# One fused decoder of five blocks on one core: the pre-norm's mean squares move from ScalarE to one-pass statistics on VectorE, and the row of norm factors moves ahead of the third weight tile

**Profiler page.** One profiled execution on the slowest core, in us unless ns is written; L12 is line 12 of the kernel. 1 busy time (PEld: TensorE's weight loads), 2 busy tenths in 40 slices (PEclk: granted clock), 3 DMA queues, 4 the chain that ended last, 5 costly groups with the idle time before them and its releaser, 6 DMA issues.

```text
span 2372.7 us, 43379 instructions
## 1 busy us (share of the span) xinstructions
PE 2203.7 (93%) x16013; PEld 2022.3 (85%) x16013; DVE 1533.3 (65%) x2397; ACT 1060.2 (45%) x1520; POOL 501.5 (21%) x536
## 2 busy tenths in 40 slices
PE   5999989999999968899989999899999999588999
PEld 5998779979899767699789977898799998358999
DVE  5874868846588477588478657686455456826553
ACT  4334555534555345555343345554533334324343
POOL 1220005500044057044012100153033000000330
PEclk9999999999999989899999999999999999558999
DMA  4555035564455532255545540455455563003554
GB/s 148 192 177 191 23 131 179 183 203 149 164 169 190 186 110 70 97 168 187 186 147 189 178 158 28 143 187 184 152 169 167 177 194 99 1 0 107 184 183 146
DMA packets 299750, 349.72 MB, mean 147 GB/s; under 512 B 7479, under 2 KB 254925, under 8 KB 299662
## 3 DMA queue, kind: packets, MB, share of 16 engines
q1 hardware_dynamic: 297940, 346.55, 44.9%
q10 hardware_dynamic: 1466, 1.80, 0.2%
q0 software_dynamic: 256, 0.17, 0.0%
HBM read 345.82 MB, written 2.68 MB: 147 GB/s over the span
## 4 chain that ended last, share of the span: by engine, by line
PE 81%; DVE 8%; ACT 6%; issue 3%; DMA 1%; SPq 0%; POOL 0%; DVEq 0%; ACTq 0%; POOLq 0%
PE ps L1962 23%; PE ps L1964 23%; PE ps L1963 23%; DVE w_lo L1452 3%; ACT w_hi L1068 3%; PE ps L2275 2%; PE ps L2243 1%; PE ps L2219 1%; PE ps L2230 1%; DVE res L1559 1%; DVE scaled_out L1553 1%; PE ps L913 1%; PE ps L1992 1%; ACT L646 1%; PE ps L906 1%
## 5 line engine op out<-in xcount | busy, mean ns | idle before, releaser
L1452 DVE TENSOR_TENSOR w_lo<-raw,w_hi 128x2048 fp32r<-128x2048 f32 (+2 forms) x328 | 746.2, 2275 | 543.9 <-ACT w_hi L1068 543.9
L1962 PE MATMUL ps<-a_hi,w_hi 128*128 128x256 f32 (+1 forms) x3352 | 965.6, 288 | 35.9 <-DVE w_lo L1452 12.9
L1963 PE MATMUL ps<-a_lo,w_hi 128*128 128x256 f32 (+1 forms) x3352 | 958.0, 286 | 0.0
L1964 PE MATMUL ps<-a_hi,w_lo 128*128 128x256 f32 (+1 forms) x3352 | 957.5, 286 | 0.0
L1068 ACT CAST w_hi<-raw 128x2048 fp32r<-128x2048 f32 (+2 forms) x328 | 613.4, 1870 | 623.2 <-PE ps L1964 595.3
L1962 PEld LDWEIGHTS ps<-a_hi,w_hi 128*128 128x128 f32 x3352 | 646.1, 193 | 41.0 <-DVE w_lo L1452 20.5
L1964 PEld LDWEIGHTS ps<-a_hi,w_lo 128*128 128x128 f32 x3352 | 646.2, 193 | 0.0
L1963 PEld LDWEIGHTS ps<-a_lo,w_hi 128*128 128x128 f32 x3352 | 643.6, 192 | 0.1
L1881 POOL TENSOR_TENSOR hs<-sg,cv 128x256 f32<-128x256 f32 x88 | 65.3, 742 | 681.0 <-DVE cv L1721 681.0
L1888 POOL CAST hid_hi<-hs 128x256 f32 (+3 forms) x132 | 143.9, 1090 | 286.5 <-DVE hs L1767 272.2
L1962 PE MATMUL ps<-w_hi,hid_hi 128*128 128x512 f32 x480 | 190.8, 397 | 9.2 <-DVE w_lo L1452 8.9
(11 more groups left out here) (262 smaller groups left out, 2541.8 us busy)
## 6 DMA issues: line engine op xcount, KB each, us to landing
raw<-in_ffn_w_in_dram SPq DMA_DIRECT2D x88, 1024.0 KB, 5.1
raw<-in_attn_w_qkv_dram SPq DMA_DIRECT2D x72, 1024.0 KB, 5.0
raw<-in_ffn_w_out_dram SPq DMA_DIRECT2D x32, 1024.0 KB, 5.0
raw<-in_ffn_w_gate_dram SPq DMA_DIRECT2D x22, 1024.0 KB, 5.3
raw<-in_ffn_w_up_dram SPq DMA_DIRECT2D x22, 1024.0 KB, 5.3
raw<-in_ffn_w_down_dram SPq DMA_DIRECT2D x16, 896.0 KB, 4.7
raw<-in_ffn_w_out_dram SPq DMA_DIRECT2D x16, 768.0 KB, 4.4
raw<-in_sc_w_in_dram SPq DMA_DIRECT2D x12, 1024.0 KB, 5.2
```

Of the source, the lines that this page charges most:

```text
L1452: dve.tensor_tensor(slab_view(w_lo, ph, j, j % 2), slab_view(raw, ph, j, j % 2), slab_view(w_hi, ph, j, j % 2).bitcast(F32), ALU.subtract) ...
L1962: pe.matmul(o, wh, xh, start=start, stop=False)
L1963: pe.matmul(o, wh, xl, start=False, stop=False)
L1964: return pe.matmul(o, wl, xh, start=False, stop=stop)
```

**Timings so far.**

- median of 3 runs: 2373.27 us (2373.18 to 2373.66)
- profiled execution, its own time: 2374.57 us
- its span, on which the profile's times stand: 2372.7 us
- granted TensorE clock, mean: 0.947
- PE busy: 2203.7 us (93%)
- DVE busy: 1533.3 us (65%)
- ACT busy: 1060.2 us (45%)
- POOL busy: 501.5 us (21%)
- the chain that ended last, by engine: PE 81%, DVE 8%, ACT 6%, issue 3%, DMA 1%
- HBM read: 345.82 MB, 147 GB/s over the span

**Reference program.**

```python
def rms_norm(x, g):
    xf = x.astype(jnp.float32)
    y = xf * lax.rsqrt(jnp.mean(xf * xf, axis=-1, keepdims=True) + EPS_RMS)
    return (y * g.astype(jnp.float32)).astype(x.dtype)

def conv_ffn(x, w_in, w_conv, w_out):
    u = causal_dwconv(x @ w_in, w_conv)
    g, v = jnp.split(u, 2, axis=-1)
    return (jax.nn.silu(g) * v) @ w_out

for i in range(DEPTH):                       # 4 layers
    a = rms_norm(h, mix_norm_pre[i])
    m = mixer(a)                             # attention, short conv, conformer conv, attention
    h = h + rms_norm(m, mix_norm_post[i])
    f = conv_ffn(rms_norm(h, ffn_norm_pre[i]), ffn_w_in[i], ffn_w_conv[i], ffn_w_out[i])
    h = h + rms_norm(f, ffn_norm_post[i])
```

**Change tried.**

- DVE takes one-pass statistics (count, mean, variance) of the four chunks of `h`, one after each of the first four `a_lo`; after the fifth `a_lo` it joins them to mean and variance and forms mean squared plus variance, the mean square.
- ACT's four squares with their sums, and its small bias step, go. Its root of both columns at once stands between the seventh and the eighth `a_hi`, behind a wait for DVE.
- DVE's reciprocal and its two diagonals stand between the seventh and the eighth `a_lo`.
- PE's row of factors stands ahead of the second slab's tiles instead of behind the third tile, except in the norm with 272 tokens, where it stays.
- ACT's table load, `w_hi` of slab (1, 0) and row copy keep their order, as does DVE's `w_lo` of slab (1, 0) ahead of the drains.

```diff
--- before.py
+++ after.py
@@ -407,6 +407,8 @@
         lexp = small[:, 18:20]
         sub08 = small[:, 20:21]
         rcol, rcol8 = small[:, 44:47], small[:, 48:51]
+        hstat = sb("hstat", [P, 30])
+        hms = hstat[:, 28:30]
         osum, obias, ostd, orstd = cols1[:, 0:4], cols1[:, 4:6], cols1[:, 6:8], cols1[:, 8:10]
         hsum, hbias, hstd, rtok = cols1[:, 10:15], cols1[:, 15:17], cols1[:, 17:20], cols1[:, 20:23]
         relb = small[0:BUCKETS + 1, 32:40]
@@ -441,8 +443,8 @@
         scaled, rcol_done, rcol_ready, square_ready = (
             sem("scaled"), sem("rcol_done"), sem("rcol_ready"), sem("square_ready"))
         post_std, post_rstd, out_scaled, turned = sem("post_std"), sem("post_rstd"), sem("out_scaled"), sem("turned")
-        hsq_ready, hbias_ready, hstd_ready, rtok_ready = (
-            sem("hsq_ready"), sem("hbias_ready"), sem("hstd_ready"), sem("rtok_ready"))
+        hsq_ready, hst_ready, hag_ready, hms_ready, hstd_ready, rtok_ready = (
+            sem("hsq_ready"), sem("hst_ready"), sem("hag_ready"), sem("hms_ready"), sem("hstd_ready"), sem("rtok_ready"))
         spread_ready, row_done, row_ready = sem("spread_ready"), sem("row_done"), sem("row_ready")
         gain_landed, bias_row_landed, meta_landed = sem("gain_landed"), sem("bias_row_landed"), sem("meta_landed")
         tap_ready, silu_ready, hid_mul, hid_hi_ready, hid_ready = (
@@ -1103,30 +1105,16 @@
                         act.activation(o, src, ACT.Copy, scale=g).then_inc(ahi_ready, 1)
                         if w == TW:
                             act.copy(h[:, k, :], turned_h(k, w)).then_inc(hT_ready, 1)
+                        if k == KD - 2:
+                            act.wait_ge(hms_ready, 2 * B["tok"] + 2)
+                            act.activation(hstd[:, 0:2], hms, ACT.Sqrt, bias=eps_rms).then_inc(hstd_ready, 1)
                     if n and ph.prior in gaps:
                         split_hi(ph.dense, 0, 1)
-                    for c in range(4):
-                        if n:
-                            act.wait_ge(h_ready, 4 * (B["post"] - 1) + 2 * (c % 2) + c // 2 + 1)
-                        else:
-                            act.wait_ge(x_landed, 32)
-                        if c >= 2:
-                            act.wait_ge(hsq_ready, 4 * B["tok"] + c - 1)
-                        act.activation(square_out[:, c % 2, :], h_chunk(c), ACT.Square, accum_out=hsum[:, c:c + 1]
-                                       ).then_inc(hsq_ready, 1)
                     if w == TW:
                         act.wait_ge(meta_landed, 16)
-                        act.wait_ge(hsq_ready, 4 * B["tok"] + 4)
                         act.activation(square_out[0:META].rearrange("p a c -> p (a c)"), m_stage[:], ACT.Square, accum_out=hsum[0:META, 4:5]
                                        ).then_inc(hsq_ready, 1)
-                    act.wait_ge(hsq_ready, 4 * B["tok"] + 4)
-                    act.activation(hbias, hsum[:, 0:2], ACT.Identity, scale=1.0 / D, bias=eps_rms).then_inc(hbias_ready, 1)
-                    act.wait_ge(hbias_ready, B["tok"] + 1)
-                    for t in range(2):
-                        act.activation(hstd[:, t:t + 1], hsum[:, 2 + t:3 + t], ACT.Sqrt, bias=hbias[:, t:t + 1],
-                                       scale=1.0 / D).then_inc(hstd_ready, 1)
-                    if w == TW:
-                        act.wait_ge(hsq_ready, 4 * B["tok"] + 5)
+                        act.wait_ge(hsq_ready, 1)
                         act.activation(hstd[0:META, 2:3], hsum[0:META, 4:5], ACT.Sqrt, bias=eps_rms[0:META], scale=1.0 / D
                                        ).then_inc(hstd_ready, 1)
                     if ph.follows in TABLES:
@@ -1521,22 +1509,54 @@
 
                 if ph.kind == "prenorm":
                     n, w = B["pre"], ph.w
+
+                    def moments(c):
+
+                        at = 12 * (c % 2) + 6 * (c // 2)
+                        dve.bn_stats(hstat[:, at:at + 6], h_chunk(c)).then_inc(hst_ready, 1)
+
+                    def mean_square(t):
+
+                        dve.wait_ge(hst_ready, 4 * B["tok"] + 4)
+                        dve.bn_aggr(hstat[:, 24 + 2 * t:26 + 2 * t], hstat[:, 12 * t:12 * t + 12]).then_inc(hag_ready, 1)
+
+                    def mean_square_end(t):
+                        dve.wait_ge(hag_ready, 2 * B["tok"] + 2)
+                        mean = hstat[:, 24 + 2 * t:25 + 2 * t]
+                        dve.scalar_tensor_tensor(out=hms[:, t:t + 1], in0=mean, scalar=mean, in1=hstat[:, 25 + 2 * t:26 + 2 * t],
+                                                 op0=ALU.mult, op1=ALU.add).then_inc(hms_ready, 1)
+
                     for k in range(KD):
                         a_low(ph, k)
+                        if ph.before is not None:
+                            continue
+                        if k == 0 and n:
+                            dve.wait_ge(h_ready, 4 * B["post"])
+                        if k == 0 and not n:
+                            dve.wait_ge(x_landed, 32)
+                        if k < 4:
+                            moments(k)
+                        if k == 4:
+                            mean_square(0)
+                            mean_square(1)
+                            mean_square_end(0)
+                            mean_square_end(1)
+                        if k == KD - 2:
+                            dve.wait_ge(hstd_ready, B["tok"] + 1)
+                            dve.reciprocal(rtok[:, 0:2], hstd[:, 0:2]).then_inc(rtok_ready, 1)
+                            dve.wait_ge(rtok_ready, B["tok"] + 1)
+                            for t in range(2):
+                                op = dve.tensor_scalar(spread[:, t, :], ident[:], rtok[:, t:t + 1], None, ALU.mult)
+                            if w != TW:
+                                op.then_inc(spread_ready, 1)
                     if n:
                         split_lo(ph.dense, 0, 1)
                     if ph.before is None:
-                        dve.wait_ge(hstd_ready, 2 * B["tok"] + 2)
-                        dve.reciprocal(rtok[:, 0:2], hstd[:, 0:2]).then_inc(rtok_ready, 1)
-                        dve.wait_ge(rtok_ready, B["tok"] + 1)
-                        for t in range(2):
-                            op = dve.tensor_scalar(spread[:, t, :], ident[:], rtok[:, t:t + 1], None, ALU.mult)
                         if w == TW:
-                            dve.wait_ge(hstd_ready, 2 * B["tok"] + 3)
+                            dve.wait_ge(hstd_ready, B["tok"] + 2)
                             link(dve.reciprocal(rtok[0:META, 2:3], hstd[0:META, 2:3]))
                             op = dve.tensor_scalar(spread[0:META, 2, 0:META], ident[0:META, 0:META], rtok[0:META, 2:3], None,
-                                                   ALU.mult)
-                        op.then_inc(spread_ready, 1)
+                                                   ALU.mult).then_inc(spread_ready, 1)
                         split_lo(ph.dense, 1, 0)
                         dve.wait_ge(row_ready, B["tok"] + 1)
                     else:
@@ -2068,9 +2088,11 @@
                                      a_hi[:, k, 0:w], a_lo[:, k, 0:w], k == 0, k == KD - 1)
                         mm.then_inc(tile_done, 1)
 
+                    if tok and w != TW:
+                        spread_row()
                     slab_split(ph, 0, 1)
                     tile(0, 2)
-                    if tok:
+                    if tok and w == TW:
                         spread_row()
                     tile(0, 3)
                     with pe.Fori(1, ph.n) as i:
```

**After the run.** Run time went down by 1.2%.

The changed kernel took 2342.18 us (median of 4 runs, 2339.91 to 2346.89) against 2373.22 us before (2368.3 to 2373.66). The ratio is 0.9877, 95% interval 0.9863 to 0.9891: 31 us faster, where 12.5 us had been forecast. The profiled execution took 2342.96 us, with a span of 2340.8 us.

A forecast was written before the change was run, and what follows sets the result against it. PE's two idle gaps behind each of nine norms were taken as the cost: -14.0 - 3 + 5.5 = -11.5, about 1 us more from conformer and SwiGLU norms, so 2373.3 - 12.5 = 2360.8 us, range 2354 to 2368.

The forecast's parts named there:

- The direction: Whole kernel: faster by over 0.2% at chance 0.87, within 0.2% at 0.09, slower at 0.04.
- the path: Norms: four squares leave ACT, so `w_hi` of slab (1, 0) and all that hangs on it come about 2.4 us earlier.
- The waits for banks: PE's waits for its first bank, 8.4 us at four FFN norms, 5.6 at two attention norms: nearly all 14.0 gone.
- The clock: PE over the whole kernel: fewer gaps may also keep the clock up a little; no size given.
- The joining, the root and the diagonals: Last `a_lo` and second slab's `w_lo` delayed: 0.5 us charged in each of nine norms, one more at the first, 5.5.
- The row of factors in the first gap: PE's first gap behind the norm: the row costs nothing there, saving 0.36 us in each of eight norms, about 3.
- The statistics on DVE: DVE's four statistics of 0.68 us fit its idle time among the first four `a_lo`, at no charge.
- Shorter waits of the conformer and SwiGLU norms: Conformer and SwiGLU norms: shorter waits add about 1 us of gain.

**Why the prediction was wrong.**

The direction and the path were right; the time came out 31 us lower, not 12.5 us, because the clock was priced at nothing. Of the 31.9 us by which the span fell, 17.2 us were PE's idle time, where 12.5 us had been forecast, and 14.7 us were faster matmuls, where nothing had been.

**Main cause.** ScalarE reached the `w_hi` of slab (1, 0) about 3.3 us earlier (measured at the first FFN), since four squares (0.62 us each), a small step and two roots had gone from ahead of it. DVE's drains wait behind that slab's `w_lo`, so PE's waits for its banks behind the six norms ahead of an FFN or attention, 2.0 to 3.6 us each, went from 14.0 us in all to 0.5 us. With them went the stretches at 1.2 GHz that had come at or behind each of the six. These six norms account for about 25 of the 31.9 us. Over the kernel PE's idle time fell by 17.2 us and its busy time, for the same work, by 14.7 us; about 10 us of the latter lie in these six stretches. Adding ScalarE work back shows both parts: with four squares back the kernel took 2349.64 us, with waits of about 1.5 us at four of the norms and none of the six stretches; with five, 2369.61 us, with waits of 2.1 to 3.1 us and all six stretches. That is the time of the kernel before (2369.59 us beside it).

**The waits for banks, 14.0 us taken as gone.** Right: 13.5 us went. The `w_hi` came 3.3 us earlier where 2.4 us had been reckoned, as the forecast counted the squares alone, without the small step and the roots.

**The clock, named and given no number.** This is the step that failed. The forecast said that fewer gaps "may also keep the clock up a little" and left it out of its sum. It measured 14.7 us of PE's busy time, of which about 10 us lie in the stretches behind the six waits. The row was there to be read in the trace of the kernel before: behind a wait that ended at 657.00, PE was busy for the full 4 us of 658 to 662 at a granted clock of 0.59, and did 23 matmuls where it does 36 at full clock. Half of 3.4 us at half clock is 1.7 us a norm, on top of the 2.0 us of the wait. Two runs of the kernel before with useless matmuls in these waits show the wait as the cause of the stretch: with 15 of them in each (1.7 us) the six stretches went and the kernel took 2365.07 us, against 2370.74 us without; with 5 (0.6 us), waits of 1.4 us were left at four norms, and none of these four had its stretch. By the Trainium skill, TensorE: Matmul & The Clock Gate, section "HAM oscillation — how this bites in real kernels", half of the time at half clock is lost. As an estimate by that section, the 42 us less at 1.2 GHz (250.6 against 208.2 us) would make 21 us. The busy time shows less, 14.7 us, as PE is not busy in all of the half-clock time: in the kernel before it was busy for 64.66 us of the 95 us from 2030 to 2125, all at half clock.

**The joining, the root and the diagonals, charged at 5.5 us.** The second term that was mis-sized: they cost about 0.3 us. The eighth `a_lo` had slack at PE. The waits for `a_lo` rose only from 6.9 to 7.2 us, all of it at the first norm, where the root's table load of 1.28 us stands ahead of the eighth `a_hi`. The second slab's `w_lo`, which was to come later, came no later to speak of: with the row of factors back in its old place, so that nothing fills PE's first gap (its wait for that `w_lo`), the gap is 1.88 us at the first FFN, as in the kernel before, and 0.51 to 0.52 us at five later norms, where it had been 0.47 us.

**The row of factors in the first gap, 3 us.** Right as a mechanism and in idle time, not resolved in the kernel's time. PE's waits for `w_lo` fell by 3.2 us (21.8 to 18.6). With the row alone put back behind the third tile, PE's idle time rose by 3.5 us, but the kernel took 2342.85 us against 2342.18 us, and both kernels' runs spread over 5 to 7 us. Where the first gap is long, at the first FFN and the short convolution, the row cut it from 1.88 to 1.43 us; with the row put back, a stretch at half clock came at both.

**The statistics on DVE, free.** Right in effect: 0.68 us each, 24.6 us in all. At the first FFN they do not quite fit DVE's idle time and put the third to fifth `a_lo` some 0.5 to 1.2 us later, but PE, which was not yet short of them, waited no longer.

**Shorter waits of the conformer and SwiGLU norms, 1 us.** Right in kind, somewhat small: two waits of PE for ScalarE at the SwiGLU, 1.1 and 0.9 us, went.

**What stays open.** The rule behind the clock is not settled. Waits for the first bank of 1.1 to 1.6 us were never followed by a stretch in the traces (12 of them) and waits of 1.99 to 2.17 us at the last four norms always were (8 of them), but with the four squares back one of 1.97 us and one of 2.45 us were not. So the length of the wait decides mostly, not alone. Also, 2.0 us of the difference between the two traces lies in the last 350 us, in the last block, which the change does not touch. Those took 350.3 to 350.4 us in the three traces of the kernel before and its variants with useless matmuls, and 345.4 to 348.8 us in the five of the changed kernel and its variants, with 106 to 125 us at half clock; whether the change made them shorter was not shown. And the kernel before was somewhat faster in later runs: medians of 2370.74 us (10 runs) and 2369.59 us (23 runs) in place of 2373.22 us, so that 2 to 4 us of the 31 us lie within what it varies by.

**What to carry to other kernels.**

A wait of TensorE can cost nearly twice its length when the stretch behind it runs at half clock, so add up granted clock by stretch as well as waits before pricing a change, and read the two apart: idle time from the waits, lost clock from busy time for the same count of matmuls. Work on a second engine that stands in order ahead of the next slab's split can be on the critical path though that engine is 45% busy: four squares put back, 2.5 us of it per norm, cost 7.5 us (2342.18 to 2349.64), and a fifth, 0.6 us per norm, 20 us more (2369.61), as the wait at most norms went from 1.5 to 2.1 us. Where such a wait can't be removed, filling it, wholly or in part, with matmuls that nobody reads can pay for itself: 2365.07 us against 2370.74 us here.

**What the runs showed of the hardware.**

- Half clock behind waits as short as 2 us: a stretch is 3.4 us long, and a matmul of 256 columns takes 0.41 us in it in place of 0.28 us. From the timeline of the kernel before, behind the wait of 2.03 us:

```profile
657.70 0.28 PE L1964 MATMUL ps<-a_hi,w_lo 128*128 128x256 f32 x1
657.82 0.37 PE L1962 MATMUL ps<-a_hi,w_hi 128*128 128x256 f32 x1
657.98 0.42 PE L1963 MATMUL ps<-a_lo,w_hi 128*128 128x256 f32 x1
```

Here the clock does not fall in the wait but some 0.8 us after PE has taken up work again, so the list of waits alone does not show it. Over the six norms of that trace it fell between 1.2 us ahead of the end of the wait and 1.2 us behind it.

- A steep response: with four squares already put back, a fifth in each of the nine norms, 5.6 us of ScalarE work in all, made 20.0 us. In the two traces 3.4 us were idle time and 16.7 us slower matmuls, about 10 us of them behind the six waits.
